# Attention of a two-layer mixer: where a group of key tiles begins on TensorE

**Profile.** The page is one execution under the profiler, slowest core; times in us unless marked ns, Lnnn a source line. Parts: engine busy times, 40 slices in busy tenths (PEclk is TensorE's granted clock), DMA queues, the critical chain, the costliest instruction groups (busy, mean ns, idle before and its releaser), DMA issues.

```text
span 2195.9 us, 36267 instructions
## 1 busy us (share of the span) xinstructions
PE 2120.0 (97%) x13185; PEld 2036.2 (93%) x13185; DVE 1045.3 (48%) x2639; ACT 887.2 (40%) x2223; POOL 752.5 (34%) x728
## 2 busy tenths in 40 slices
PE   6999999999999999999999999999999999999997
PEld 4899979888899999999989998888888999999997
DVE  3441268777855667663162313877875011120313
ACT  2521268888831212113152214888886121121312
POOL 1323134544422243333441322444543123433252
PEclk9999999999999999999999999999999999999999
DMA  9711000000343333224255100000014111111132
GB/s 285 260 36 31 26 1 2 1 1 2 125 155 96 94 86 91 81 72 143 70 194 164 31 11 26 1 2 1 2 57 163 37 49 37 51 44 42 55 125 86
DMA packets 194623, 155.69 MB, mean 71 GB/s; under 512 B 8636, under 2 KB 186000, under 8 KB 193424
## 3 DMA queue, kind: packets, MB, share of 16 engines
q1 hardware_dynamic: 194448, 153.38, 22.7%
HBM read 124.89 MB, written 28.48 MB: 70 GB/s over the span
## 4 chain that ended last, share of the span: by engine, by line
PE 87%; DVE 5%; issue 3%; ACT 3%; DMA 1%; POOL 0%; SPq 0%; DVEq 0%; ACTq 0%; POOLq 0%
PE ps L1649 23%; PE ps L1651 23%; PE ps L1650 23%; PE ps L1841 5%; PE ps L1866 3%; PE ps L1867 3%; DVE probsT L1507 1%; DVE partmax L1494 1%; PE ps L1659 1%; DMA raw<-in_w_mod 1%; PE ps L1884 1%; PE ps L1845 1%; ACT mixed_out L903 1%; DVE mod_sums L1306 1%; DVE xn_high L1276 0%
## 5 line engine op out<-in xcount | busy, mean ns | idle before, releaser
L1649 PE MATMUL ps<-xn_high,split_br 128*128 128x384 f32 x1584 | 531.7, 336 | 0.0
L1651 PE MATMUL ps<-xn_high,split_br 128*128 128x384 f32 x1584 | 529.3, 334 | 0.0
L1650 PE MATMUL ps<-xn_low,split_br 128*128 128x384 f32 x1584 | 529.2, 334 | 0.0
L1001 ACT ACTIVATE sigmoids<-ps 128x384 f32<-128x384 f32 x144 | 70.5, 493 | 612.1 <-PE ps L1651 612.1
L1043 POOL TENSOR_TENSOR split_br<-raw,split_br 128x1024 fp32r<-128x1024 f32 x82 | 198.0, 2415 | 320.5 <-ACT split_br L729 320.5
L1650 PEld LDWEIGHTS ps<-xn_low,split_br 128*128 128x128 f32 x1584 | 297.5, 188 | 0.0
L1649 PEld LDWEIGHTS ps<-xn_high,split_br 128*128 128x128 f32 x1584 | 297.4, 188 | 0.0
L1651 PEld LDWEIGHTS ps<-xn_high,split_br 128*128 128x128 f32 x1584 | 297.3, 188 | 0.0
L1507 DVE TENSOR_TENSOR probsT<-ps,probsT 128x384 fp32r<-128x384 f32 x384 | 213.3, 556 | 86.5 <-ACT probsT L884 52.2
L868 ACT ACTIVATE probs<-ps,negmax 128x384 f32<-128x384 f32 (+1 forms) x400 | 229.4, 574 | 5.3 <-DVE negmax L1500 5.3
L884 ACT ACTIVATE probsT<-ps 128x384 fp32r<-128x384 f32 x384 | 188.6, 491 | 81.9 <-PE ps L1841 54.4
(11 more groups left out here) (228 smaller groups left out, 4150.2 us busy)
## 6 DMA issues: line engine op xcount, KB each, us to landing
raw<-in_w_in SPq DMA_DIRECT2D x74, 512.0 KB, 4.0
raw<-in_w_mod SPq DMA_DIRECT2D x48, 512.0 KB, 5.3
park_high<-xn_high SPq DMA_DIRECT2D x6, 1536.0 KB, 6.1
park_low<-xn_low SPq DMA_DIRECT2D x6, 1536.0 KB, 10.6
xn_high<-park_high SPq DMA_DIRECT2D x2, 4608.0 KB, 16.1
rows<-in_x_sample SPq DMA_DIRECT2D x16, 512.0 KB, 6.7
raw<-in_w_out SPq DMA_DIRECT2D x16, 512.0 KB, 6.6
rows_mid<-rows SPq DMA_DIRECT2D x9, 512.0 KB, 2.6
```

The lines of the kernel that those rows point to most:

```text
L1649: mm(out, wh, xh, start=first, stop=False)
L1650: mm(out, wh, xl, start=False, stop=False)
L1651: return mm(out, wl, xh, start=False, stop=last)
```

**Timings so far.**

| | before |
|---|---|
| median of 3 runs | 2198.72 us (2196.66 to 2199.6) |
| profiled execution, span | 2195.9 us |
| PE busy | 2120.0 us, 97% |
| DVE, ACT, POOL busy | 48%, 40%, 34% |
| PE share of the chain that ended last | 87% |
| PE busy from 420 to 460 us (attention, layer 0) | 38.39 of 40.00 us |
| DVE, ACT busy there | 32.11, 32.09 us |
| granted clock of PE there | 1.00 |

**Computes.**

```python
def one(qblk):
    s = jnp.einsum('bqhd,bkhd->bhqk', qblk, k, preferred_element_type=jnp.float32) * scale
    p = jax.nn.softmax(s, axis=-1).astype(v.dtype)
    return jnp.einsum('bhqk,bkhd->bqhd', p, v)
```

**Change tried.** The first step of a group leaves its second slot empty and has three key tiles in its third; the second step has two in each slot. The number of matmuls, their shapes and the step in which a group ends stay as they are. The prompt group (last lines) stays too.

```diff
     if j in (3, 5, 7) and h < HEADS:
-        slots[1], slots[2] = (h, (j - 3) // 2, (0, 1)), (h, (j - 3) // 2, (2, 3, 4))
+        slots[2] = (h, (j - 3) // 2, (0, 1, 2))
     if j in (4, 6, 8) and h < HEADS:
-        slots = [(h, (j - 4) // 2, (5,)), (h, (j - 4) // 2, (6, 7)), (h, (j - 4) // 2, (8,))]
+        slots = [(h, (j - 4) // 2, (3, 4)), (h, (j - 4) // 2, (5, 6)), (h, (j - 4) // 2, (7, 8))]
     if h and j == 0:
-        slots[1], slots[2] = (h - 1, 3, (0, 1)), (h - 1, 3, (2, 3, 4))
+        slots[2] = (h - 1, 3, (0, 1, 2))
     if h and j == 1:
-        slots = [(h - 1, 3, (5,)), (h - 1, 3, (6, 7)), (h - 1, 3, (8,))]
+        slots = [(h - 1, 3, (3, 4)), (h - 1, 3, (5, 6)), (h - 1, 3, (7, 8))]
     if h and j == 2:
         slots[1] = (h - 1, 4, (0,))
```

**Outcome.** The kernel needs nearly the same time, 0.2% more.

The changed kernel takes 2202.47 us (median of 11 runs, 2201.0 to 2203.75) against 2198.35 us (11 runs): a ratio of 1.002, 95% interval 1.0013 to 1.0027. It is slower by 4.1 us, 0.2%.

What follows compares the result with a forecast made beforehand. The prediction took TensorE to bound the attention (38.39 of 40.00 us busy). It added +1 us at the heads' boundaries and +2.4 us inside the heads, about +3 us, to reach 2201.5 us, range 2193 to 2209.

Steps and rivals of the forecast that it cites:

- TensorE sets the pace in the attention, so moved matmuls cost the same: Attention: TensorE is busy 38.39 of 40.00 us, so only its idle time can be won.
- Nearly all of the 11.0 us stand at 16 boundaries, 0.64 us each: Head boundaries: the large groups' wait for the mix's bank stands only there, 10.2 us in all.
- The wait at the boundary is not won, because the prompt turn needs reciprocals that DVE makes behind the unmix: Head boundary: the 0.64 us are not won; the prompt tile's turn could run at about 457.8 instead of 457.96.
- Net 0.07 us a boundary, 1 us in all: Head boundaries: 0.3 us lost to two postponed tiles, about 0.24 us given back by the earlier third turn.
- A new wait of about 0.1 us at the third turn in three steps of a head, 4.8 us, half of it absorbed: Odd steps inside a head: third turn comes 0.47 us sooner, before DVE reads out its bank; +2.4 us left.
- The other side, 2192 us, the boundary's chain moving up and the odd steps losing nothing: Boundaries: ACT and DVE get turns sooner, two thirds of 10.2 us won; faster by over 0.2% had chance 0.17.

**Why the prediction was right, and where it was not.**

**The main cause.** (A mixed tile is two matmuls of the product of probabilities by values; a turn is a transpose of probabilities; the unmix is DVE's addition that frees the mix's PSUM bank, behind ACT's lift of the other half.) The change takes mixed tiles out of steps in which TensorE waits for ACT and DVE anyway, where they cost little or nothing, and puts them into steps where they take their full time; and the wait that it was to spare at a head's boundary is met again, two instructions on, as a wait for DVE's reciprocals. The number for the first: with the two tiles of each head's first group left out altogether, the kernel gains 3.0 us (2194.96 against 2197.91 us), of the 7.7 us that they take on TensorE (16 times 0.48 us); in eight of the 16 heads it gains nothing there. What the tiles did not cost in their old step is what the change loses, in either kind of head: 0.48 us less a gain of 0.30 to 0.35 us against a loss of 0.12 to 0.17 us, and 0.48 us less nothing against 0.45 to 0.47 us. With that group alone begun late, without any other change, the kernel falls 4.8 us behind over the two steps and ends 2.0 us later (2199.82 against 2197.86 us). The number for the second: with the last group of a head alone begun late, the waits of TensorE for the reciprocals rise from none to 10.8 us, while the 7.9 us that the large groups waited for the unmix at the boundaries are gone, and the kernel takes 2.1 us more (2199.97 against 2197.86 us, with an interval that begins at nothing; 2.0 us by the traces). The two medians add up to the 4.1 us of the change. That is so only because the two groups between them cost little on balance, 0.2 us by the traces: with the whole change steps six and seven lose 2.9 us more than with these two together, and the stretch from step eight to the next head's second step wins 3.0 us more.

**The time.** 2201.5 us was predicted, 2193 to 2209, as no clear change; 2202.47 us was measured, 4.1 us over before instead of 3. The direction and the range held. The chances can hardly be judged: slower by over 0.2% had 0.33, within 0.2% had 0.5, and the outcome lies on the border of the two, 0.19% by the medians with an interval of 0.13% to 0.27%. That the sum came so near is in part luck. It had 1 us lost at the boundaries and 2.4 us inside the heads. With the whole change, step eight of a head to step three of the next wins 0.9 us and steps four to seven lose 5.6 us; the two errors have opposite signs.

**"TensorE sets the pace in the attention, so moved matmuls cost the same."** The first half is true on average (38.39 of 40.00 us busy); the second is the step that was wrong in kind. In the fourth step of half of the heads TensorE is busy and yet not the one that sets the pace: in the third head the third turn starts 2.40 us behind the first whether the four matmuls of the two tiles stand in between or not. (In the other heads the step gets 0.30 to 0.35 us shorter without them.) A busy share of 96% hid that these matmuls were on no path. The sum put the price of the emptied slot in as a new wait of 0.1 us, where it is up to 0.48 us of work that was free before and is paid for a step later.

**"Nearly all of the 11.0 us stand at 16 boundaries, 0.64 us each."** This was read from one boundary. There are 14, for the last head of a layer has none behind it; six waits there are 0.64 us and eight 0.51 us, 7.9 us together. The other 3.1 us are three waits inside the last head of each layer. One of the eight and one of the last head's, before the change:

```profile
340.63 0.39 PE L1866 MATMUL ps<-probsT,head_values 128*128 128x256 f32 x1 [0.51 <-DVE mixed_out L1528]
...
586.78 0.38 PE L1866 MATMUL ps<-probsT,head_values 128*128 128x256 f32 x1 [0.40 <-DVE mixed_out L1528]
```

**"The wait at the boundary is not won, because the prompt turn needs reciprocals that DVE makes behind the unmix."** This held, and to the instruction: at the boundary that it was read from, TensorE idles 0.67 us for sum_inv after the change, where it idled 0.64 us for mixed_out. But the reciprocals are only the first of several. With the whole change and DVE's row sums put ahead of the unmix, those waits are gone and the attention gains 1.3 us of 7.3 us: 0.2 us at each of the six boundaries with a wait of 0.67 us, nothing at the eight with 0.41 us. At one of the six, the next wait is that of the third score product, for the bank that ACT's exponential reads out. The Trainium skill (Perfetto Trace Analysis, Optimization Strategy) says to find the gaps on the most contended engine and to make what they wait for start sooner or end faster. The trace agrees in that each gap has one wait behind it that can be taken away, and adds that closing the gap gives back the distance to the next wait, 0.2 us at this boundary, not the gap's length, 0.67 us.

**"Net 0.07 us a boundary, 1 us in all."** The terms were 0.3 us lost, for two tiles still to be done, and 0.24 us given back, because the group before ends its chain one tile earlier. Both are there. With the last group alone begun late, so that nothing is given back, TensorE is 0.15 to 0.23 us behind at the first turn of the second step, the two owed tiles counted in. With the whole change it is about 0.1 us ahead at eight boundaries and as much as 0.09 us behind at the other six, 0.3 us ahead in all. What the sum left out comes after: with either kernel TensorE gains 0.2 us in the second step at 12 of the 14 boundaries, where the two owed tiles take up time that it waited before, and loses 0.2 us in the third, at the prompt group and the third turn. So the last group alone ends 2.0 us behind in the traces. Why the third step loses as much as the second gains is not shown.

**"A new wait of about 0.1 us at the third turn in three steps of a head, 4.8 us, half of it absorbed."** The mechanism was right in that the turn comes to a bank that DVE has not read. The 2.4 us that were to be left are near the 2.5 us by which the first group alone falls behind in the attention, and near half of its 4.8 us is absorbed, in step six. But that match is chance: the loss is not spread evenly over the fourth, sixth and eighth steps. With the whole change the fourth and fifth lose 4.8 us, 0.12 to 0.17 us in half of the heads and 0.45 to 0.47 us in the others, and the sixth and seventh lose 0.8 us, so that with every group begun late less is absorbed inside the heads than with one. The row on which the 0.1 us rested was of the sixth step, and the fourth is another: there the prompt group's lift and unmix stand ahead of the read-out.

**The other side, 2192 us, the boundary's chain moving up and the odd steps losing nothing.** The chain moved up by no more than the tile that was forecast: DVE's unmix begins 1.26 us after the start of the group's last matmul (457.06 to 458.32) where it was 1.49 us (455.40 to 456.89). And the steps inside a head did lose.

What stays open: in the third, fifth and seventh head of a layer the fourth step is held longer than in the others; the trace of the third shows the lift waiting 0.60 us for GpSimd there. Why the last head, which has no work for a next head beside it, behaves like these is not shown. With the prompt group's lift and unmix put behind the first turn's read-out, the attention won 1.4 us in the trace and nothing by the medians (4.2 us over before, the change 4.1), so how much of the fourth step's loss that chain holds is not settled. The second and third groups were not begun late alone, and a second bank for the mix was not tried.

**What to carry to other kernels.**

A busy engine need not be the one that sets the pace: before work is moved out of a step, ask whether the next wait of that step would come earlier without it. If the instruction behind it starts at the same time with or without the work, the work is free there, and it may have to be paid in full where it goes. And a wait that is to be spared is worth the distance to the next wait behind it, in program order, on the same engine; list two or three of them before the first is priced.

**What was not expected.**

The list of waits tells less than the starts. Idle time in the two attention stretches (300 to 620 us and 1370 to 1700 us) grew from 33.1 to 38.2 us, by 5.1 us, while the attention grew by 4.7 us; but with the row sums put ahead of the unmix it is 33.9 us, 0.7 us over before, and the attention is still 3.4 us longer than before. Where matmuls overlap, a wait of one or two tenths of a microsecond shows as no idle time at all: ahead of the second turn of a head's sixth step the starts are 0.34 us apart before the change and 0.23 us after it, and neither row names any idle time. The starts of one recurring instruction, subtracted trace from trace, put the same loss at the same step of all heads of one kind within a few hundredths of a microsecond, where medians of 11 runs had an interval of two microseconds either way.
